# Attention's bias and mask added in the score banks through the identity, in place of products with exponentials

### Which function is being tuned?

```python
def neighbourhood_attention(q, k, v, k_ctx, v_ctx, rel_bias):
    ...
    scale = Dh ** -0.5                       # Dh = 64
    s_nb = jnp.einsum('brchd,brikhd->bhrcik', qg, kg).astype(jnp.float32) * scale + bias[None]
    s_nb = jnp.where(col_mask[:, None, :], s_nb, -jnp.inf)
    ...
    s_ctx = jnp.einsum('brchd,bkhd->bhrck', qg, k_ctx).astype(jnp.float32) * scale
    p = jax.nn.softmax(jnp.concatenate([s_nb, s_ctx], axis=-1), axis=-1).astype(v.dtype)
    ...
    o = (jnp.einsum('bhrcik,brikhd->brchd', p_nb, vg)
         + jnp.einsum('bhrck,bkhd->brchd', p_ctx, v_ctx))
    return o.reshape(B, L, H * Dh)
```

### What was edited?

The tables are used as loaded, without Exp. In each key step, an additional matmul with the 128x128 identity as weights writes the table's columns into the score bank, and the score matmul accumulates onto it. The factor 0.125 moves from ScalarE's Exp into the scales of the keys. VectorE's product goes away, and the value matmuls wait for ScalarE's Exp itself. TensorE waits at the end of the projection stage for the four tables.

```diff
         def act_qkv():
@@
-                act.wait_ge(gt_ld.h, gt_ld.at(16))
+                act.wait_ge(gprod_done.h, gprod_done.at(1))
@@
-                    act.wait_ge(gprod_done.h, gprod_done.at(1))
+                    act.wait_ge(gprod_done.h, gprod_done.at(2))
@@
-                hl, part = i // 4, i % 4
-                if part == 0:
-                    act.wait_ge(ebt_ld[hl].h, ebt_ld[hl].at(16))
-                act.activation(out=ebt[hl][:, part * 960:(part + 1) * 960],
-                               in_=ebt[hl][:, part * 960:(part + 1) * 960], func=AF.Exp).then_inc(eb_exp.h, 1)
@@ dve_qkv
+            dve.tensor_scalar(out=gtmp[:, 0:1], in0=gtmp[:, 0:1], scalar1=0.125, scalar2=None,
+                              op0=ALU.mult).then_inc(gprod_done.h, 1)
+            dve.wait_ge(gprod_done.h, gprod_done.at(1))
             dve.tensor_tensor(out=gprod[:, :], in0=gtmp[:, 0:1], in1=gtmp[:, 1:2],
                               op=ALU.mult).then_inc(gprod_done.h, 1)
@@ end of the projection stage
         pe.wait_ge(vc_ld.h, vc_ld.at(16))
+        for hl in range(4):
+            pe.wait_ge(ebt_ld[hl].h, ebt_ld[hl].at(16))
@@ core stage, the load of w_out's first half into the tables' space
-            pool.wait_ge(sig("bm_done").h, sig("bm_done").at(32))
+            pool.wait_ge(sig("sc_mm").h, sig("sc_mm").at(40))
@@ pe_core, scores
+                        pe.matmul(psS[s % 3][:, c0:c1], lhsT=identb[:, :],
+                                  rhs=ebt[hl][:, bias_col(j) + c0:bias_col(j) + c1], start=True, stop=False)
                         m = pe.matmul(psS[s % 3][:, c0:c1], lhsT=KT[pr, c, j * 128:(j + 1) * 128],
-                                      rhs=QT[pr, c, lo * 64 + c0:lo * 64 + c1], start=True, stop=True)
+                                      rhs=QT[pr, c, lo * 64 + c0:lo * 64 + c1], start=False, stop=True)
@@ pe_core, values
-                pe.wait_ge(bm_done.h, bm_done.at(hl * 16 + last_key[i] + 1))
+                pe.wait_ge(sc_exp.h, sc_exp.at(hl * 20 + step_of["key", last_key[i]] + 1))
@@ act_core
-                                   func=AF.Exp, scale=0.125).then_inc(sc_exp.h, 1)
+                                   func=AF.Exp).then_inc(sc_exp.h, 1)
@@ dve_core
-                if s < 80:
-                    hl, (kind, j) = s // 20, STEPS[s % 20]
-                    if kind == "key":
-                        n = (key_rows(j)[1] - key_rows(j)[0]) * 64
-                        p = PT[(hl * 16 + j) % NPT][:, PAD:PAD + n]
-                        dve.wait_ge(sc_exp.h, sc_exp.at(s + 1))
-                        dve.tensor_tensor(out=p, in0=p, in1=ebt[hl][:, bias_col(j):bias_col(j) + n],
-                                          op=ALU.mult).then_inc(bm_done.h, 1)
```

More of the change, by code:

```diff
@@ L893, in attn_phase @@
         k_st = [sig("k_st0"), sig("k_st1")]
-        ln_ss, eb_exp = sig("ln_ss"), sig("eb_exp")
+        ln_ss = sig("ln_ss")
         def sp_qkv():
@@ L1093, in attn_phase @@
         pe.wait_ge(vc_ld.h, vc_ld.at(16))
+        for hl in range(4):
+            pe.wait_ge(ebt_ld[hl].h, ebt_ld[hl].at(16))
         closes(ebt_ld0=16, ebt_ld1=16, ebt_ld2=16, ebt_ld3=16, gk_ld=16, gt_ld=16, kc_ld=16, vc_ld=16, kc_tr=1,
-               kct_done=2, qk_mm=16, v_mm=16, gprod_done=1, v_ev=16, va_done=16, ss_done=16, rs_done=16,
+               kct_done=2, qk_mm=16, v_mm=16, gprod_done=2, v_ev=16, va_done=16, ss_done=16, rs_done=16,
                sq_done=16, qkb_done=16, knr_done=16, kn_done=16, q_tr=16, k_tr=16, qt_done=16, kt_done=16,
-               v_st0=128, v_st1=128, k_st0=128, k_st1=128, ln_ss=16, eb_exp=16, ada_mm=NHALF)
+               v_st0=128, v_st1=128, k_st0=128, k_st1=128, ln_ss=16, ada_mm=NHALF)
         for s_ in wm_ld:
@@ L1117, in attn_phase @@
         psOs = [psO[:, :], psT[:, :].bitcast(F32)]
-        sc_mm, sc_exp, bm_done, pv_mm, rcp_done, yt_done = (
-            sig("sc_mm"), sig("sc_exp"), sig("bm_done"), sig("pv_mm"), sig("rcp_done"), sig("yt_done"))
+        sc_mm, sc_exp, pv_mm, rcp_done, yt_done, pad_zero = (
+            sig("sc_mm"), sig("sc_exp"), sig("pv_mm"), sig("rcp_done"), sig("yt_done"), sig("pad_zero"))
         STEPS = [("ctx", u // 5) if u % 5 == 0 else ("key", u - 1 - u // 5) for u in range(20)]
@@ L1172, in pe_core @@
             scores(1)
+            pe.wait_ge(pad_zero.h, pad_zero.at(NPT))
             for s in range(80 + LAG):
@@ L1194, in act_core @@
                         act.wait_ge(pv_mm.h, pv_mm.at(g_ // 16 * 16 + last_use[g_ % 16] + 1))
-                    act.activation(out=PT[g % NPT][:, PAD:PAD + n], in_=psS[s % 3][:, 0:n], func=AF.Exp,
-                                   scale=0.125).then_inc(sc_exp.h, 1)
+                    act.activation(out=PT[g % NPT][:, PAD:PAD + n], in_=psS[s % 3][:, 0:n], func=AF.Exp).then_inc(sc_exp.h, 1)
         def dve_core():
             for t in PT:
-                dve.memset(t[:, 0:PAD], 0.0)
+                dve.memset(t[:, 0:PAD], 0.0).then_inc(pad_zero.h, 1)
             def out(u):
@@ L1228, in attn_phase @@
         dve_core()
-        closes(sc_mm=80, sc_exp=80, bm_done=64, pv_mm=64, rcp_done=16, yt_done=16)
+        closes(sc_mm=80, sc_exp=80, pad_zero=NPT, pv_mm=64, rcp_done=16, yt_done=16)
         stage_barrier()
```

### What did one profiled run look like?

The page is one execution under the profiler, slowest core; times in us unless marked ns, Lnnn a source line. Parts: engine busy times, 40 slices in busy tenths (PEclk is TensorE's granted clock), DMA queues, the critical chain, the costliest instruction groups (busy, mean ns, idle before and its releaser), DMA issues.

```text
span 2599.1 us, 37977 instructions; the slowest of 8 cores (2568.5 to 2599.1 us)
## 1 busy us (share of the span) xinstructions
PE 2231.0 (86%) x12832; PEld 1116.2 (43%) x12832; DVE 1173.2 (45%) x1853; ACT 917.7 (35%) x1568; POOL 612.6 (24%) x636
## 2 busy tenths in 40 slices
PE   4586767898897778999999688998977789999997
PEld 1133435444445443444444364444454434444444
DVE  4747433454457567213031535554575672130313
ACT  2141345745762007120202647556620071202021
POOL 1033222103002232341514012020022323415130
PEclk8598878669578889999999896595798999999999
DMA  9347726418115445654441043131154432223203
GB/s 180 39 151 193 196 90 141 74 18 167 40 66 161 135 127 81 92 80 65 66 65 17 2 125 65 18 118 40 66 159 137 120 55 46 36 33 46 36 1 130
DMA packets 155566, 225.66 MB, mean 87 GB/s; under 512 B 10067, under 2 KB 125523, under 8 KB 154451
## 3 DMA queue, kind: packets, MB, share of 16 engines
q0 software_dynamic: 86272, 74.79, 20.0%
q1 hardware_dynamic: 69108, 148.44, 17.8%
HBM read 256.04 MB, written 41.94 MB: 115 GB/s over the span
## 4 chain that ended last, share of the span: by engine, by line
PE 64%; DVE 12%; DMA 10%; ACT 6%; issue 6%; POOL 1%; ACTq 0%; SPq 0%; DVEq 0%; POOLq 0%
PE psG L1781 9%; PE psG L1762 8%; PE psO L1781 4%; PE psS L1781 4%; PE psO L1762 4%; PE psS L1762 4%; PE psG L1310 3%; DMA vout<-vf 3%; PE psS L1150 3%; DMA wm<-w_mod 2%; PE psG L437 2%; DVE uk L1548 2%; DMA xst<-x_in 2%; PE psO L1164 2%; PE psS L1469 2%
## 5 line engine op out<-in xcount | busy, mean ns | idle before, releaser
L1674 POOL TENSOR_TENSOR act<-rl 128x512 bf16<-128x512 bf16 x256 | 273.7, 1071 | 256.3 <-ACT rl L1798 255.9
L1859 DVE SCALAR_TENSOR_TENSOR xT<-psG,modv,xT 128x512 f32<-128x512 f32 x128 | 96.0, 751 | 517.7 <-PE psG L1781 517.7
L1798 ACT ACTIVATE rl<-psG 128x512 bf16<-128x512 f32 x128 | 76.4, 597 | 463.0 <-PE psG L1762 460.1
L1762 PE MATMUL psG<-hT,wr 128*128 128x512 bf16 x1024 | 233.7, 382 | 0.0
L1781 PE MATMUL psG<-act,wr 128*128 128x512 bf16 x1024 | 231.5, 379 | 0.0
L437 PE MATMUL psG<-ad,fw 128*128 128x512 bf16 x512 | 136.7, 421 | 65.9 <-DVE ad L607 35.9
L1762 PEld LDWEIGHTS psG<-hT,wr 128*128 128x128 bf16 x1024 | 100.9, 99 | 123.2 <-issue 4.1
L1220 DVE TENSOR_TENSOR PT<-PT,ebt 128x576 bf16<-128x576 bf16 (+7 forms) x256 | 113.3, 448 | 87.9 <-ACT PT L1195 84.8
L1781 PEld LDWEIGHTS psG<-act,wr 128*128 128x128 bf16 x1024 | 100.2, 98 | 120.8
L703 DVE SCALAR_TENSOR_TENSOR tmpn<-xT,modA,rstd 128x512 f32<-128x512 f32 x128 | 107.9, 885 | 71.6 <-ACT hT L711 42.8
L958 PE MATMUL psS<-wnext,hT 128*128 128x512 bf16 x512 | 131.4, 403 | 6.5 <-ACTq L206 4.2
(11 more groups left out here) (249 smaller groups left out, 3861.8 us busy)
## 6 DMA issues: line engine op xcount, KB each, us to landing
fw<-fwd SPq DMA_DIRECT2D x32, 512.0 KB, 4.7
khat<-kst SPq DMA_DIRECT2D x64, 256.0 KB, 4.3
fo<-fo SPq DMA_DIRECT2D x32, 512.0 KB, 5.7
kb<-khat SPq DMA_DIRECT2D x32, 512.0 KB, 4.4
io<-io SPq DMA_DIRECT2D x64, 256.0 KB, 3.9
wr<-w_up POOLq DMA_DIRECT2D x16, 1024.0 KB, 9.1
wr<-w_down POOLq DMA_DIRECT2D x16, 1024.0 KB, 8.3
ebt<-biasbank SPq DMA_DIRECT2D x16, 960.0 KB, 12.3
```

The source lines that it names most:

```text
L1674: pool.tensor_tensor(out=actv[:, fc, b * 512:(b + 1) * 512], in0=rl[g % 2][:, :], in1=rl[g % 2][:, :], op=ALU.mult).then_inc(sq_done.h, 1)
L1762: m = pe.matmul(BANKS[n % 4], lhsT=wts[fc // 4][:, k, (fc % 4) * 128:(fc % 4 + 1) * 128], rhs=hT[:, k, b * 512:(b + 1) * 512], start=(k == ...
L1859: dve.scalar_tensor_tensor(out=xT[:, dc, bs], in0=BANKS[n % 4], scalar=modv[:, l, 40 + dc:41 + dc], in1=xT[:, dc, bs], op0=ALU.mult, op1=A ...
```

### How fast was the old version?

| | |
|---|---|
| median of 3 runs | 2605.74 us (2602.2 to 2807.79) |
| the profiled execution | 2600.17 us, span of its slowest core 2599.1 us |
| TensorE busy | 2231.0 us (86%) |
| VectorE busy | 1173.2 us (45%) |
| ScalarE busy | 917.7 us (35%) |
| mean DMA rate | 87 GB/s |

### Did it help?

Run time went up by 5.3%.

| | before | after |
|---|---|---|
| median of 4 runs | 2603.97 us (2600.81 to 2807.79) | 2741.53 us (2736.36 to 2745.03) |
| ratio | | 1.0529, 95% interval 1.0483 to 1.0574: slower |
| spans by core in the profiled run | 2568.5 to 2599.1 us | 2678.7 to 2737.5 us |
| a core stage | 80 us on all cores | 87.7 to 121.7 us |

What follows compares the result with a forecast made beforehand. TensorE at granted clock 0.50 was taken to bound the attention cores. From 2606 us, 72 for faster heads and about 10 for table exponentials gave about 2525, made 2532 for some low-clock steps; range 2500 to 2732 us.

Steps and rivals of the forecast that it cites:

- That TensorE bounds the core and VectorE's products are off its path: In the attention cores, TensorE is busy 78.3 of 80.2 us; removing VectorE's products does not shorten the chain of waits.
- The removal of the tables' exponentials: In the stage before the attention core, exponentials leave ScalarE: 3 us for each of four, about 10 us in all.
- That half-height scores hold the clock down: In the attention cores, the 64-row score matmuls were said to keep TensorE's granted clock at 0.50.
- That 128-row identity matmuls between them would lift it for most of the core: In the attention cores, the added 128-row matmuls were thought to lift the clock from 0.50 for most of the core.
- share of full-height work: In a head, the share of time in 128-row matmuls was to rise from about 58% to about 70%.
- That a head at the upper clock would take 15.5 us: In the attention cores, 15.5 us a head in place of 20: 4.5 us over 16 heads, 72 us saved.
- Halving all of TensorE's time: In a head, 19.6 us of TensorE plus about 8.5 more was to double in speed to 14 us.
- the 14 us of the forecast: TensorE's time for a head at the upper clock, set beside ScalarE's 13.8 us.
- The price at the lower clock: In a head, the identity matmuls add about 8.5 us of TensorE: 16 steps of some 0.53 us.
- The rival of the forecast: Clock stays at 0.50 in the attention cores: 136 us more less 10, 2730 us; slower by over 2% had chance 0.26.

### Why was the prediction wrong?

The main cause: TensorE was the bound of the attention core at its lower clock (1.2 GHz), and the change put still more on TensorE without lifting that clock reliably. On the slowest core all four core stages (each walks four heads of the attention) grew from 80 to 121.6 us, every one at a granted clock of 0.50. With the identity matmuls alone taken out of the changed kernel, the stages are back at 80 us and the whole takes 2586 us, against 2742 with them.

- **That TensorE bounds the core and VectorE's products are off its path: right.** With the products and the identity matmuls both gone, VectorE's work in a stage fell from 36.9 to 9.7 us and the stage stayed at 79.8 us. The removal of the tables' exponentials was put at 10 us in all; that kernel took 0.9962 of the time of before, 10 us less, with nothing gained in the core stages.
- **That half-height scores hold the clock down: right.** With the kernel before and nothing changed but scores over 128 rows in place of 64 (which sum two heads and so compute something else), the clock in the core stages went from 0.50 to 0.96, a stage from 80 to 53 us, and the whole from 2599.5 to 2487.0 us. Alternation of heights alone does not account for it: in the kernel after, with 225 changes of height a stage, the clock rose in 12 of 32 stages, and with its identity matmuls over 64 rows, with 97 changes, in none. TensorE's busy share says nothing of this: it was 98% at 0.50 and 83% at 0.96. The Trainium skill, "TensorE: Matmul & The Clock Gate", section "What's actually happening", says the clock is set by how busy the engine has been recently. By the profile's busy time that does not hold here, where 121.6 busy us of 121.6 stayed at the lower level.
- **That 128-row identity matmuls between them would lift it for most of the core: the step that failed.** The forecast argued from a share of full-height work that rises from 58% to 70%, which is no measured condition. The shares were misread as well: the chain of before gives 0.39 us for five value matmuls and 0.11 us for two, so that 108 of them are 7.7 us, about 39% of a head's 20 us, and 57% with the 8.5 us added. In the changed kernel the clock rose in 12 of 32 core stages, 11 times right behind the values that end a head and once just ahead of them, and in 20 it did not; with 64-row identity matmuls it rose in none of 32. So the 128-row work does help the clock up, but not reliably, and the metric is the slowest of eight cores: in the profiled run one core had no rise in any stage, and its 2737.5 us were the time, at a mean clock of 0.852. The slowest cores of the three other runs had 0.850 to 0.852 too. A lift that comes in some stages only is lost where the slowest of eight cores counts.
- **That a head at the upper clock would take 15.5 us: wrong as well.** A step of 576 columns took 1.12 us there, against 1.09 us before the change at the lower clock. Stages with one, two and three lifted heads took 111.7, 99.6 and 87.7 us: 12 us less for each further head, so that a head took about 18.4 us in place of 30.4. Even a full lift would thus have gained about 1.6 us a head on the 20 us of before, an estimate of 26 us in all, not 72. What was missed is the weight load: going from 128-row to 64-row weights and back, the load did not start until the matmul before it had streamed, and some 0.10 us stayed bare each time, at either clock (at the upper one the score matmul of 512 columns, behind a change of height, took 0.32 us and the identity matmul of 512 columns, behind none, 0.22). Halving all of TensorE's time was therefore wrong. With all operands at 128 rows the loads were hidden and a stage took 57 us, 14.3 us a head, which is close to the 14 us of the forecast.
- **The price at the lower clock: 8.5 us a head forecast, 10.4 measured** (30.4 less 20). The columns are 26 of the 41.6 us that a stage grew: with identity matmuls of the score's own height, and thus no more changes of height than before, a stage took 106.3 us. The other 15 come with 128 more changes of height in a stage; 11 of them went when both identity matmuls of a step were put ahead of both scores, which takes out 96 of these changes (110.5 us a stage). The rival of the forecast, a clock that stays at 0.50, was named with 2730 us, and a time slower by over 2% had a chance of 0.26. On the slowest core it is what happened. Its four core stages grew by 166 us where the rival put 136, a difference that the bare loads (61 us in all, for which the sum had no term) more than cover. The whole, which grew by 138 us, passed the range's end of 2732 us by 10.

On the weight loads, the Trainium skill, same page, section "Step-by-step: what each phase is for", says that a load is pulled ahead of running matmuls when the row groups do not conflict or when it goes to the background buffer. The traces agree for equal heights (loads 0.03 us apart, in the kernel with 128-row scores) and show that it was not so between 128 and 64 rows (0.46 us of idle loader ahead of a 0.10 us load).

What stays open: what brings the clock up in one stage and not in another. In the changed kernel 11 of the 12 rises came right behind the 1.2 us of values that end a head, which the other stages and the kernel before pass as well without a rise; no run here varied that part. A kernel with 128-row scores that computes the right thing, in which the other head's rows are zero, was not tried either, so what it would cost to make the zeros is not known.

### What carries over to other kernels?

Before moving work to an engine that bounds a stage, look at its granted clock in that stage: at 0.50 with 98% busy, the question is what keeps the clock low (here the 64-row operands, 80 us against 53 a stage), not which other engine can be relieved. Work handed to TensorE was paid here in full at the low clock (26 us a stage), and mixed with another operand height it paid for bare weight loads too (15 us a stage): keep matmuls of one height together. And where the slowest of eight cores counts, a clock that rises on some cores only is no gain.

### What did the runs show of the hardware that was not expected?

- Score and identity matmuls over 64 rows, with 128-row value matmuls between them and TensorE 100% busy, left the clock at 0.50 for whole stages of 106 us; the same matmuls over 128 rows brought 0.95 and more over the stage.
- A load of weights behind a matmul of another height was not hidden: 0.10 to 0.12 us each, at 1.2 and at 2.4 GHz. Between operands of equal height it was hidden, also in a strict alternation of two weight tiles.
- With 128-row identity matmuls among 64-row scores the stage had two outcomes: the clock stayed at 0.50 for all 121.6 us, or it rose once, at or near a head's end, and stayed up to the end of the stage; cores of one run, with the same program, differed by up to 34 us in one stage.
